# Matmuls of ones in TensorE's first waits and ahead of the last unit of the head-output projection

## The chip, the cores and the metric

One Trainium2 chip, all 8 cores, one launch. Every core runs the same program on its own 32 query tokens (the 256-token sequence is cut by query). No data passes between cores. The metric is device time in microseconds of the slowest core.

## The reference, cut to what matters

```python
D_MODEL, SEQ, DEPTH = 1024, 256, 1
def reference(x, ...):
    xn = rms_norm(x, norm1_g)
    (hq, hf, hi, hg, mq, mk, mv, mi, mf, mo, nq, nkc, nvc, nks, nvs, nkw, nvw, ng,
     rq, rk, rv, rg) = jnp.split(xn @ w_in, IN_OFFSETS, axis=-1)
    outs = (hgrn2_mixer(...), mlstm_mixer(...), nsa_mixer(...), retention_mixer(...))
    merged = sum(jax.nn.sigmoid(xn @ w_gate[m]) * (outs[m] @ w_up[m]) for m in range(4))
    x = x + merged @ w_out
    x = x + peer_ffn(rms_norm(x, norm2_g), peer_wq, peer_keys, peer_u, peer_v)
    return x
```

`peer_ffn` scores each token against 8 heads of 2 x 128 keys, takes 16 of 16384 experts per head, and gathers the experts' rows of `peer_u` and `peer_v` (4 KB each). All tensors are float32.

## The kernel before

The work has two stages. In the first, weights stream through a ring of ten slots, one *unit* (1 MB as a rule, two k-tiles or eight smaller blocks) per slot. `GROUPS` fixes their order: hf, hqrq (2 units), small, mk, mq, qh (4 units, units 6 to 9), kskw (unit 10), the gates, and so on up to wq1, 50 units in all. SyncE issues unit n at L305 once TensorE has finished unit n - 10 (semaphore `proj_full`). All units go over one hardware queue.

TensorE's program is one written-out order. `proj(name)` waits for the group's PSUM bank (`begin`), then for each unit (`unit`, L331), and multiplies. The line of a matmul tells its form: L344 (hf, mk, kcvc: 128x256 products), L351 (kskw, rk and others: the same size), L367 (mq), L382 (the query forms qh, gates, up, out, wq: four column groups of 32 columns). A float32 matmul shows in the trace as two records of MATMUL and two of weight load.

The start runs so. GpSimd fills constants (`ones`, `mean_w` and others) and sets `filled`. ScalarE squares x in four parts as they arrive (`x_squared`, L672). TensorE sums the squares over the partitions with `ones` as weights, 8 matmuls of 32 columns (L436), first all four parts with i = 0, then all four with i = 1. ScalarE copies the sums (L667), TensorE adds the quarters with `mean_w` (L440), VectorE and ScalarE make the root and VectorE scales x into `xn` (L847). Beside that TensorE begins hf on the unscaled x (L344). Group hqrq waits for all of `xn`.

After qh TensorE transposes the conv queries (`turn("mqT", ...)`, L418), projects kskw (L351), and goes on to the small score matmuls of the HGRN2 mixer (L473, L476), which need VectorE's `hg_scaled`.

The second stage is PEER. VectorE picks experts from the scores (the picks' numbers are written at L1118), GpSimd issues 64 gathers of 128 rows of 4 KB (L1225), VectorE takes dot products with the rows of u (L1161), and VectorE (L1174) and TensorE (L638) sum the rows of v.

PSUM banks: three for the projection groups, five taken in turn by the `JOBS`. Bank `xq` is that of job 4, bank `mqT` that of job 5. `xq` is first used by the kernel proper well after the start, and `mqT`'s bank was used before by `rms1p`.

Of the kernel before, what the change touches and what calls it, by code (L numbers as in the profile page):

```python
# [21 lines left out]
P = 128  # L22
T = 256
# [9 lines left out]
QUARTERS = P // NQ  # L33
# [79 lines left out]
def build(nc, x_in, consts_in, rows_in, level_in, params_in, units_in, keys_in, u_tab, v_tab, out):  # L113
# [3 lines left out]
    with ExitStack() as ctx:  # L117
# [52 lines left out]
        ones, reset = tile("ones", T), tile("reset", T)  # L170
# [149 lines left out]
        def _(pe):  # L320
# [9 lines left out]
            def unit(n, k=KD, width=256):  # L330
                pe.wait_ge(w_loaded[n % WSLOTS], 16 * (n // WSLOTS + 1))  # L331
                return wslot(n)[:, 0:k * width].rearrange("p (k n) -> p k n", k=k)

            def proj(name, queries=None, tokens=xn):
# [12 lines left out]
                elif form == "KT":  # L347
                    w = unit(u0)
                    for a in range(NT):
                        for k in range(KD):  # L350
                            last = mm(o[:, a * 256:(a + 1) * 256], xn[:, k, a * P:(a + 1) * P], w[:, k, :],  # L351
                                      start=(k == 0), stop=(k == KD - 1))
                    last.then_inc(proj_full, 1)
                elif form == "SMALL":
                    w = unit(u0, KD, SMALL_W)

                    for i in range(2):
                        for j in range(QUARTERS):
                            last = mm(o[j * NQ:(j + 1) * NQ, 0:T], w[:, 2 * j + i, :], xn[:, 2 * j + i, :],
                                      start=(i == 0), stop=(i == 1))  # L360
                    last.then_inc(proj_full, 1)
                elif form == "CONV":

                    w = unit(u0)
                    for k in range(KD):
                        for f in range(2):
                            last = mm(o[64 * f:64 * f + CONVQ, 0:P], xn[:, k, 0:CONVQ], w[:, k, f * P:(f + 1) * P],  # L367
                                      start=(k == 0), stop=(k == KD - 1))
                    last.then_inc(proj_full, 1)
                else:  # L370
                    n, rows_, width = UNITS_OF[name], 2, 1024
                    if name == "hqrq":
                        rows_, width = 4, 512
                    elif name == "qh":
                        width = H * QH_W
                    c = width // QUARTERS
                    for u in range(n):
                        w = unit(u0 + u, rows_, width)
                        for i in range(rows_):
                            k = u * rows_ + i  # L380
                            for j in range(QUARTERS):
                                last = mm(o[j * NQ:(j + 1) * NQ, 0:c], queries(k), w[:, i, j * c:(j + 1) * c],  # L382
                                          start=(k == 0), stop=(k == n * rows_ - 1))
                        last.then_inc(proj_full, 1)

            own = lambda k: xn[:, k, 0:NQ]

# [39 lines left out]

            pe.wait_ge(filled, 1)
            o = begin("rms1p")  # L430
            for i in range(2):
                for j in range(QUARTERS):
                    if i == 0:
                        pe.wait_ge(S["x_squared"], j + 1)
                    k = 2 * j + i
                    last = mm(o[j * NQ:(j + 1) * NQ, 0:T], ones[:, 0:NQ], xsq[:, k * T:(k + 1) * T],  # L436
                              start=(i == 0), stop=(i == 1))
            last.then_inc(job_full, 1)
            pe.wait_ge(*taken_by("rms1p"))
            mm(begin("rms1")[:, 0:T], mean_w, xpart, start=True, stop=True).then_inc(job_full, 1)  # L440
# [927 lines left out]
```

## Time and profile before

| | |
|---|---|
| median of 3 runs | 286.39 us (284.87 to 286.63) |
| span of the profiled execution, slowest core (6) | 285.9 us |
| the profiled execution's own time | not given apart from its span |
| spans of all cores | 279.6 to 285.9 us |
| TensorE busy (matmul), weight loads | 174.0 us, 118.3 us |
| VectorE, ScalarE, GpSimd busy | 142.4, 60.9, 72.5 us |
| moved by DMA | 88.25 MB, mean 309 GB/s |

The span is from the first to the last instruction of the slowest core. The page also gives the granted TensorE clock, as a share of full speed (1.00 is 2.4 GHz, 0.50 is 1.2 GHz). An engine's idle time costs only where nothing else is being waited for.

### The profile page before, as it was taken

How to read it: one execution, taken by the hardware profiler on the slowest of the kernel's cores; microseconds unless marked ns; L12 is line 12 of the kernel's file. 1: busy time of each engine (PE TensorE's matmuls, PEld its weight loads, DVE VectorE, ACT ScalarE, POOL GpSimd, SP SyncE). 2: the span in 40 equal slices, each digit the busy share in tenths (PEclk: the TensorE clock that was granted, in tenths of full speed). 3: DMA queues.
4: the chain of work that ended last, by engine and by line, in shares of the span. 5: the costliest groups of instructions: out<-in, count | busy, mean ns of one | idle time of the engine just before them, and what ended most of it. 6: DMA issues, size and time to landing. Idle time of an engine off the chain costs nothing.

```text
span 285.9 us, 4405 instructions; the slowest of 8 cores (279.6 to 285.9 us)
## 1 busy us (share of the span) xinstructions
PE 174.0 (61%) x1749; PEld 118.3 (41%) x1749; DVE 142.4 (50%) x375; ACT 60.9 (21%) x113; POOL 72.5 (25%) x84
## 2 busy tenths in 40 slices
PE   2799959999999939999988875000000000087245
PEld 0488717867877836777845452000000000033001
DVE  1272668578603101011251186059999985688341
ACT  3408653525022206161010121020000200000000
POOL 2000000000030000000000017747777778873000
PEclk9999975959999979888888885555555555565655
DMA  6999999999999989999979998999999999999951
GB/s 162 334 342 318 325 334 347 339 338 330 345 336 343 332 293 256 299 334 338 350 274 289 334 317 240 312 332 337 315 334 334 308 334 335 319 318 345 319 220 38
DMA packets 17788, 88.25 MB, mean 309 GB/s; under 512 B 1988, under 2 KB 2404, under 8 KB 11496
## 3 DMA queue, kind: packets, MB, share of 16 engines
q1 hardware_dynamic: 8552, 54.42, 57.5%
q0 software_dynamic: 9216, 33.56, 35.9%
q8 instruction: 14, 0.23, 0.4%
q14 instruction: 6, 0.05, 0.0%
HBM read 87.84 MB, written 0.13 MB: 308 GB/s over the span
## 4 chain that ended last, share of the span: by engine, by line
PE 44%; issue 20%; DMA 18%; DVE 11%; POOL 3%; ACT 1%; another core or an unknown queue 1%; SPq 0%; DVEq 0%; ACTq 0%
PE ps L351 17%; PE ps L382 10%; DMA mixers<-in_v_tab,mixers 8%; DMA ring<-in_units 8%; PE ps L344 5%; DVE mixers L1161 2%; POOL mixers L1225 2%; DMA xin<-in_x 2%; PE ps L418 2%; PE ps L525 2%; DVE mixers L1101 1%; PE ps L476 1%; PE ps L397 1%; POOL ring L1225 1%; PE ps L638 1%
## 5 line engine op out<-in xcount | busy, mean ns | idle before, releaser
L638 PE MATMUL ps<-mixers 128*32 128x256 f32 x72 | 8.8, 634 | 76.4 <-DVE mixers L1168 71.5
L351 PE MATMUL ps<-ring,xin 128*128 128x256 f32 x192 | 50.2, 427 | 0.5 <-DMA ring<-in_units 0.5
L351 PEld LDWEIGHTS ps<-ring,xin 128*128 128x128 f32 x192 | 41.1, 217 | 8.0 <-issue 1.1
L1225 POOL DMA_INDIRECT mixers<-in_u_tab,mixers x16 | 15.3, 956 | 90.1 <-DVE mixers L1118 85.6
L638 PEld LDWEIGHTS ps<-mixers 128*32 128x32 f32 x72 | 2.9, 158 | 81.7 <-issue 73.3
L382 PE MATMUL ps<-ring,xin 128*32 128x256 f32 (+2 forms) x384 | 23.9, 403 | 3.4 <-DMA ring<-in_units 3.4
L667 ACT ACTIVATE mixers<-ps 128x256 f32<-128x256 f32 (+7 forms) x27 | 11.2, 415 | 48.6 <-PE ps L351 18.1
L1161 DVE CUSTOM_DVE_ANT_0 mixers<-mixers 128x1024 f32<-128x1024 f32 x16 | 19.6, 1224 | 3.9 <-DVE mixers L1161 1.9
L382 PE MATMUL ps<-ring,mixers 128*32 128x256 f32 x256 | 18.9, 450 | 3.8 <-DMA ring<-in_units 3.2
L1161 DVE CUSTOM_DVE_ANT_0 mixers<-ring,mixers 128x1024 f32<-128x1024 f32 x16 | 19.6, 1225 | 2.3 <-DVE mixers L1161 1.0
L1225 POOL DMA_INDIRECT ring<-in_v_tab,mixers x16 | 19.2, 1202 | 4.9 <-issue 4.0
L1225 POOL DMA_INDIRECT mixers<-in_v_tab,mixers x16 | 17.3, 1080 | 5.8 <-issue 4.6
L1225 POOL DMA_INDIRECT ring<-in_u_tab,mixers x16 | 15.8, 985 | 7.9 <-issue 4.6
L1203 POOL TENSOR_TENSOR mixers<-mixers,psb 128x512 f32<-128x512 f32 x2 | 2.2, 1090 | 61.3 <-ACT mixers L667 61.2
L382 PEld LDWEIGHTS ps<-ring,xin 128*32 128x32 f32 x384 | 12.0, 120 | 13.1 <-DMA ring<-in_units 4.4
L638 PE MATMUL ps<-ring,mixers 128*32 128x256 f32 x64 | 10.7, 588 | 8.8 <-DMA ring<-in_v_tab,mixers 5.7
L344 PE MATMUL ps<-xin,ring 128*128 128x256 f32 x64 | 14.3, 382 | 0.2 <-DMA ring<-in_units 0.2
L382 PEld LDWEIGHTS ps<-ring,mixers 128*32 128x32 f32 x256 | 9.0, 125 | 10.8 <-DMA ring<-in_units 4.0
L344 PEld LDWEIGHTS ps<-xin,ring 128*128 128x128 f32 x64 | 12.0, 190 | 2.2 <-issue 0.7
L1174 DVE SCALAR_TENSOR_TENSOR mixers<-ring,mixers 128x1024 f32<-128x1024 f32 x8 | 10.3, 1284 | 4.0 <-DMA ring<-in_v_tab,mixers 3.8
L1174 DVE SCALAR_TENSOR_TENSOR mixers<-mixers 128x1024 f32<-128x1024 f32 x6 | 7.7, 1284 | 6.5 <-DMA mixers<-in_v_tab,mixers 5.8
L638 PEld LDWEIGHTS ps<-ring,mixers 128*32 128x32 f32 x64 | 4.4, 150 | 14.9 <-issue 7.5
(257 smaller groups left out, 234.9 us busy)
## 6 DMA issues: line engine op xcount, KB each, us to landing
ring<-in_units SPq DMA_DIRECT2D x45, 1024.0 KB, 16.1
ring<-in_units SPq DMA_DIRECT2D x4, 1036.0 KB, 25.3
mixers<-in_keys SPq DMA_DIRECT2D x2, 512.0 KB, 14.6
xin<-in_x SPq DMA_DIRECT2D x3, 256.0 KB, 6.1
csb<-in_consts SPq DMA_DIRECT2D x1, 317.0 KB, 14.6
xin<-in_x SPq DMA_DIRECT2D x1, 260.0 KB, 3.3
mixers<-in_u_tab,mixers POOLq DMA_INDIRECT x16
ring<-in_u_tab,mixers POOLq DMA_INDIRECT x16
```

Of the source, the lines that this page charges most:

```text
L344: last = mm(o[:, i * T:(i + 1) * T], w[:, k, i * P:(i + 1) * P], tokens[:, k, :], start=(k == 0), stop=(k == KD - 1))
L351: last = mm(o[:, a * 256:(a + 1) * 256], xn[:, k, a * P:(a + 1) * P], w[:, k, :], start=(k == 0), stop=(k == KD - 1))
L382: last = mm(o[j * NQ:(j + 1) * NQ, 0:c], queries(k), w[:, i, j * c:(j + 1) * c], start=(k == 0), stop=(k == n * rows_ - 1))
L397: last = mm(o[:, c:c + NQ], k[r, f, a * P:(a + 1) * P], q[r, f, :], start=True, stop=True)
L418: last = tp(o[0:src.shape[1], c:c + n], src, ident[0:n, 0:n])
L476: last = mm(o[:, c:c + NQ], h_kp[r, f, a * P:(a + 1) * P], h_qe[r, NLEV - 1, f, :], start=True, stop=True)
L525: last = mm(banks[w][c:c + BLOCKS, 0:HD], kcp[l // CMPS][r, grp, places], wcmp[r, l, :], start=(l == 0), stop=(l == CMPL - 1))
L638: last = mm(o[j * NQ:(j + 1) * NQ, 0:256], row_w[:, i, :], rows(n)[:, j * 256:(j + 1) * 256], start=(i == PE_ROWS[0]), stop=(i == PE_ROWS[ ...
L667: taken(fn(dst, bank(name) if src is None else src, ACT.Copy), name)
L1161: done(v.tensor_tensor_reduce(prod, rows(i), x2rep, 1.0, 0.0, ALU.mult, ALU.add, dots[:, i:i + 1]), S["rows_dotted"])
L1174: stt(acc, rows(n), a, acc, ALU.mult, ALU.add), S["rows_summed"])
L1225: g.indirect_dma_start(rows(n), None, u_tab if n < PICKS else v_tab, bass.IndirectOffsetOnAxis(ap=e_u[:, i:i + 1], axis=0)).then_inc(rows_ ...
```

## The change

A helper `keep_busy(n, o)` issues n float32 matmuls of `ones` (128 columns of it as weights) on `ones` (128x256) into the given bank, `start=True, stop=True`; nobody reads the result. It is called with 3 as soon as `filled` is set, with 2 after each of the first three parts of the sums of squares, and with 4 ahead of the last unit of qh (ahead of the wait for that unit's data). The 8 matmuls of the sums are reordered: both halves of a part follow each other. The bank of qh's fill is `begin("mqT")`, which adds a wait for the first job's release.

```diff
@@ proj(), query forms @@
                     for u in range(n):
+                        if name == "qh" and u == n - 1:
+                            keep_busy(4, begin("mqT"))
                         w = unit(u0 + u, rows_, width)
@@
+            def keep_busy(n, o):
+
+                for _ in range(n):
+                    mm(o[:, 0:T], ones[:, 0:P], ones, start=True, stop=True)
@@
             pe.wait_ge(filled, 1)
+            keep_busy(3, bank("xq"))
             o = begin("rms1p")
-            for i in range(2):
-                for j in range(QUARTERS):
-                    if i == 0:
-                        pe.wait_ge(S["x_squared"], j + 1)
+            for j in range(QUARTERS):
+                pe.wait_ge(S["x_squared"], j + 1)
+                for i in range(2):
                     k = 2 * j + i
                     last = mm(o[j * NQ:(j + 1) * NQ, 0:T], ones[:, 0:NQ], xsq[:, k * T:(k + 1) * T],
                               start=(i == 0), stop=(i == 1))
+                if j < QUARTERS - 1:
+                    keep_busy(2, bank("xq"))
             last.then_inc(job_full, 1)
```

## Rows read from the trace of the kernel before

**Rows 1.** The page's 40 slices: TensorE busy and granted clock, in tenths.
```profile
PE   2799959999999939999988875000000000087245
PEclk9999975959999979888888885555555555565655
```

**Rows 2.** Span and mean granted clock of two cores.
```profile
core 5: 284.4 us, clock 0.751
core 6: 285.9 us, clock 0.733
```

**Rows 3.** The chain of work that ended last, core 6: start, us, what.
```profile
12.95 8.21 PE ps L344 x32
21.18 22.39 DMA ring<-in_units
43.70 10.04 PE ps L351 x32
...
65.84 7.10 PE ps L351 x32
...
99.89 4.70 issue
...
255.96 23.57 DMA mixers<-in_v_tab,mixers
```

**Rows 4.** Timeline of TensorE, core 6: start, us, instruction, idle before and its releaser.
```profile
8.47 2.72 PE L436 MATMUL ps<-mixers 128*32 128x256 f32 x12 [1.56 <-ACT mixers L672]
...
37.50 1.08 PE L382 MATMUL ps<-ring,xin 128*32 128x259 f32 x16 [1.15 <-DMA ring<-in_units]
40.84 1.96 PE L382 MATMUL ps<-ring,xin 128*32 128x259 f32 x16 [2.26 <-DMA ring<-in_units]
42.73 0.48 PE L418 MATMUL ps<-ident,mixers 128*128 128x128 f32 x1
...
111.33 8.61 PE L351 MATMUL ps<-ring,xin 128*128 128x256 f32 x32
```

**Rows 5.** Timeline of all engines at the start, core 6.
```profile
2.06 0.10 POOL L1187 MEMSET mixers<- 128x1 f32 x1
...
8.60 0.63 ACT L672 ACTIVATE mixers<-xin 128x512 f32<-128x512 f32 x1 [0.18 <-DMA xin<-in_x]
```

**Rows 6.** Timeline of TensorE, core 2.
```profile
5.25 4.69 PE L436 MATMUL ps<-mixers 128*32 128x256 f32 x16 [5.25 <-ACT mixers L672]
...
11.01 7.07 PE L344 MATMUL ps<-mixers,ring 128*128 128x256 f32 x32
...
22.96 8.83 PE L344 MATMUL ps<-xin,ring 128*128 128x256 f32 x32 [2.14 <-DMA ring<-in_units]
```

**Rows 7.** Timeline of TensorE, core 7.
```profile
41.02 1.08 PE L382 MATMUL ps<-ring,xin 128*32 128x259 f32 x16 [1.77 <-DMA ring<-in_units]
...
44.34 8.83 PE L351 MATMUL ps<-ring,xin 128*128 128x256 f32 x32 [1.98 <-DMA ring<-in_units]
```

**Rows 8.** Stretches of core 7: length, busy of five engines, granted clock, DMA share, GB/s.
```profile
40.00:44.00 4.00, 1.34 (x17) 0.56 (x17) 3.01 (x7) 3.04 (x7) 0.00 (x0) 1.00 1.02 344
44.00:50.00 6.00, 5.66 (x19) 4.68 (x20) 5.16 (x25) 0.82 (x2) 0.00 (x0) 0.72 1.00 336
```

**Rows 9.** The same of core 6.
```profile
44.00:50.00 6.00, 6.00 (x16) 4.78 (x16) 5.29 (x21) 1.65 (x2) 0.00 (x0) 0.54 0.99 344
...
106.00:108.00 2.00, 2.00 (x33) 1.29 (x28) 0.37 (x3) 1.20 (x5) 0.00 (x0) 0.60 0.61 119
...
144.00:148.00 4.00, 3.35 (x61) 1.71 (x63) 2.46 (x8) 0.90 (x4) 0.00 (x0) 0.81 0.63 209
```

**Rows 10.** The same, 112 to 160 us, core 0 and then core 2.
```profile
112.00:160.00 48.00, 42.37 (x531) 31.41 (x534) 10.51 (x42) 11.80 (x30) 0.00 (x0) 1.00 1.00 332
...
112.00:160.00 48.00, 45.06 (x448) 31.56 (x446) 9.83 (x38) 9.49 (x24) 0.00 (x0) 0.81 0.96 316
```

**Rows 11.** Timeline of GpSimd, core 6: the first gather.
```profile
170.17 1.14 POOL L1225 DMA_INDIRECT mixers<-in_u_tab,mixers  x1 [85.55 <-DVE mixers L1118]
```

## The prediction, made before the changed kernel was run

> **What bounds the kernel now.** I read the spans first, then the page's slices, then the chain of waits, and last the timelines of TensorE on several cores. The slowest core is core 6 with a span of 285.9 us, core 5 follows with 284.4 [rows 2]. The median of the runs is 286.39 us, 0.5 above the span. No other time of the profiled execution is given, so I make the sum against the span and move the result to the median: the forecast is 286.4 plus the change of the slowest span.
>
> The chain shows three different limits. Up to 43.6 us it is the stream of weights: one entry of 22.39 us of transfer, from 21.18 us on, ends where kskw begins [rows 3]. TensorE's timeline agrees: it waits 1.15 us for the third unit of qh, 2.26 us for the fourth and 0.50 us for kskw, whose first matmul is at 43.70 us [rows 3, 4]. Whatever makes TensorE quicker ahead of that point only lengthens these waits. From 43.7 to about 165 us the chain is TensorE's own work, with one hole of 4.70 us at 99.89 us, put down to issue [rows 3]. From 170.17 us the gathers run [rows 11], and a transfer of 23.57 us that begins at 255.96 us stands close to the end of the chain [rows 3], so there the transfers bound again.
>
> The second thing to see is the clock. The slices show full clock from the start, a fall in the sixth to eighth slice, and half clock for good only from about 172 us [rows 1]. The first digits are not to be trusted: hf takes 8.21 us for 32 records on core 6 [rows 3] and 7.07 us on core 2 [rows 6], under the same printed clock, so core 6 began hf at half clock. Kskw is the same amount of work as any L351 group: 10.04 us at 43.70, against 7.10 us at 65.84 [rows 3]. In between, core 6 had 0.54 as mean granted clock from 44 to 50 us [rows 9]. So 10.04 - 7.10 = 2.94 us are lost to the clock in a place where nothing hides them. On core 7 the same group takes 8.83 us, a loss of 1.73 [rows 7].
>
> **Part 1, the first fills.** A full-clock record of this size is 7.10 / 32 = 0.222 us [rows 3], and 0.444 at half clock. keep_busy(3) is 6 records, the three calls with 2 are 12, and the sums themselves 16 as before. But the sums now come in pairs on one column group, so their four records no longer overlap with those of other groups: I count them in full, 34 records in all. They start at 2.16 us, when GpSimd's last fill ends [rows 5]. All at half clock would be 34 x 0.444 = 15.1 us, ending at 17.3; all at full clock 7.5 us, but then the last part of x holds them, whose square ends at 9.23 us [rows 5], and the last pair ends at 10.1. Core 2 shows that such a run raises the clock: 4.69 us of sums without a gap, from 5.25 us, and hf at full clock right behind [rows 6]. So I take the clock to rise between 5.5 and 9 us. With the rise at 5.5, 7.5 records are done by then (3.3 us / 0.444), the other 26.5 need 5.9 us, and the sums end at 11.4 us; with the rise at 9, 15.4 are done, 18.6 need 4.1 us, and they end at 13.1. Before, they ended at 8.47 + 2.72 = 11.19 us [rows 4]. That is 0.2 to 1.9 us later. Hf then runs in 7.1 instead of 8.21 us [rows 3, 6] and L440's two records save some 0.4 us. The sum at hf's end is between 1.3 us earlier and 0.4 us later.
>
> None of it reaches the end. Behind it stand the waits for units on core 6: 1.15 + 2.26 + 0.50 = 3.91 us [rows 4, 3]. An earlier TensorE waits longer, a later one shorter. I enter 0, with bounds of 0 and +0.3: queued behind the sums are ScalarE's copy, the root, VectorE's scaling of x and so hqrq, and a TensorE up to 2 us late would still be covered after part 2 has taken its 1.8 us out of the 3.9. Core 2 shows the one danger of being early: after a fast hf it waits 2.14 us for mk's unit, and mk then takes 8.83 us, at half clock in part; it still reached kskw at its usual time [rows 6]. That costs nothing either.
>
> **Part 2, the fill ahead of qh's last unit.** Four matmuls are 8 records, 8 x 0.222 = 1.78 us at full clock. The third unit's work ends at 37.50 + 1.08 = 38.58 us, so the fill lasts until 40.36, and the fourth unit's work began at 40.84 [rows 4]. It fits. If the clock has fallen before it begins, it takes 3.55 us, until 42.1, qh's last unit ends at 44.1 instead of 42.7, and kskw starts about 1.2 us late; but then TensorE has worked without a gap for 6 us, and kskw runs fast. The bounds of the fill's own cost are 0 and +1.2 us; I take 0. The wait in begin("mqT") is for a release of 11 us and costs nothing, and nobody but TensorE's own later work is queued behind it.
>
> What it brings depends on where the clock would have fallen. On core 6 it had fallen before the last unit of qh, which took 1.96 us instead of the 1.08 of the unit before [rows 4]. The fill stands inside the gap that preceded this. On core 7 the last unit still ran in 1.08 us and the clock was 1.00 from 40 to 44 us [rows 7, 8]; it fell after 44, to a mean of 0.72 [rows 8]. What preceded this fall was the gap behind qh: a short transpose, and then 1.98 us of waiting for kskw's unit [rows 7]. The fill stands ahead of the unit, not in this gap. So a core like 7 may gain nothing. Which pattern a core shows is a matter of where its fall lands, and I take both as about equally likely after the change, a little more for the full gain since the gap ahead is gone. Per core the gain is between 0 and 2.94 us, typically 1.7 where the clock is kept.
>
> **From kskw to the end.** After 43.7 us TensorE has no gap until 97 us. If it comes 2 to 3 us sooner, VectorE and ScalarE must keep up. Their work for the score matmuls is done by then, and what follows waits on TensorE in its turn, so I carry the whole gain. No wait for a unit is in the chain between the two L351 groups of [rows 3]. The stream must follow as well: it has a dip of 0.61 at 106 us (119 GB/s) and one of 0.63 from 144 to 148 us [rows 9], both because TensorE frees slots late. Together these are about 0.8 + 1.5 = 2.3 us of idle transfer time, and a little more around them. With an earlier TensorE they shrink. So a gain up to about 3 us can go through; beyond this the stream binds. I carry it 1 to 1 and keep 0.7 to 1 as its bounds, since the cores share memory.
>
> The hole of 4.70 us lies inside a run of 256 very short records and falls in it whatever comes first; I take it to be instructions that arrive too late, behind the weights. The change adds 52 instructions ahead of it, so it moves a little forward. Its price may change by -0.5 to +1.6 us; I enter 0.
>
> **Sum.** The slowest core matters. If core 6 keeps its clock it ends at 285.9 - 2.9 = 283.0. Core 5 then stands at 284.4 if it gains nothing and at 282.7 if it gains 1.7. With eight cores, one or two slow ones usually gain nothing: 284.4, which is 1.5 less than 285.9. The forecast is 286.4 - 1.5 = 284.9 us.
>
> The Trainium skill, TensorE: Matmul & The Clock Gate, says in part 1 that for modelling the penalty of warming up is under 1% of a typical kernel's span. By that rule all of this would be inside 1%, under 2.9 us. The trace agrees in size, since the one uncovered piece is 2.94 us at most.
>
> **The rivals.**
> (a) The forecast: part of the cores keep the clock, the slowest span falls by 0.7 to 2.2 us. Time 284.9. For it speak the two patterns of cores 6 and 7. Chance 0.50.
> (b) All slow cores keep it, and the gain reaches the end whole: 286.4 - 2.9 = 283.5, down to 282.6 if the hole shrinks too. For it speaks that TensorE is now busy for 1.8 of the 2.3 us of the longer gap. Chance 0.21.
> (c) The change doesn't do what it says: the clock falls behind qh instead of ahead of it, as on core 7, and kskw is as slow as before. Time 286.4, between 285.8 and 287. Chance 0.21.
> (d) Slower: a third level of the clock comes sooner. From 112 to 160 us core 2 runs at 0.81 and core 0 at 1.00 [rows 10]; core 6 has 0.81 too [rows 9], and its L351 group at 111.33 us takes 8.61 us instead of 7.10 [rows 4, 3], 21% more. If a busier TensorE brings 0.81 on at 64 us instead of 112, some 40 us of matmul work grow by 8.4 us; less the 2.9 gained, the time is about 292. It decides against the change once 14 us of work more fall under it (2.9 / 0.21). Against it: from 65.84 us the clock was full for 40 us of unbroken work without it [rows 1, 3]. Chance 0.08.
>
> **How the numbers follow.** The likeliest case is (a), 284.9. The low end takes in most of (b), 282.8; the high end takes in (c), 287.0; what is left out is (d) and the tail of (b), under 2 in 10. A measurement of this kernel tells about 1% from no change, that is 283.5 to 289.3 us. Faster than that: half of (b) and the lower tail of (a), 0.10 + 0.12 = 0.22. Slower: (d), 0.07. The rest, 0.71, is within 1%.
>
> **What would show it.** Step one: hf in 7.1 us on most cores, its end within 1.5 us of the old one, and the waits for qh's units as long as before or longer. Step two: eight more records, of 1.78 us in all, ahead of qh's last unit, which takes 1.08 us on all cores. Kskw's start is unchanged within the spread of the stream, and its length is 7.1 us on some cores and 8.8 on others. Step three: the first gather comes earlier by what kskw saved. The prediction is wrong if kskw is 7.1 us on all cores and the time falls by 3 us or more, if the fills end so late that kskw's start moves, if the hole at 99.9 us changes by over 1 us, or if 0.81 appears before 100 us.

## The result: 3.3% slower at the first timing, and the profile after

| | before | changed |
|---|---|---|
| median | 286.51 us | 294.82 us |
| executions | 286.39, 284.87, 286.63, 297.17, 289.45, 286.01 | 294.47, 296.57, 292.93, 295.68, 295.16, 291.93 |
| ratio, 95% interval | | 1.033 [1.027, 1.0391] |
| profiled execution | span 285.9 | time 292.93, span 291.1 |

The time was forecast at 284.9 us, between 282.8 and 287.0; it is 294.82. To read the ratios, here and below, one must know that they leave out executions in which one die is markedly longer at a lower clock, while the medians take in all. Here this lower clock is nearly the whole effect: it is in all six executions of the changed kernel, and of the six before only one (297.17 us) is as long as they are. The first three of the six times before are those that stood on record ahead of the prediction.

**Spans and clocks**, answering to [rows 2].

```profile
core 2: 276.5 us, clock 0.803
...
core 5: 277.3 us, clock 0.778
core 6: 288.1 us, clock 0.694
core 7: 291.1 us, clock 0.706
```

Cores 0 to 5 need 276.5 to 279.1 us, where before no core was under 279.6. Cores 6 and 7 alone set the time. In the other five executions the same two cores have 288.7 to 294.7 us at clocks of 0.691 to 0.708 (in two of them cores 0 and 1 are late as well).

**The slices** of core 7, 7.28 us each, to be held against [rows 1]; the last line is the mean busy share of the DMA engines.

```profile
PE   6999999999999998999998886000000011432244
...
PEclk9998888868887586888888888755555555555557
DMA  6999999999999923999969997999999999999981
```

The clock digit is 9 in the first three slices only, to 21.8 us, and then 8 at best, where before it was 9 in most slices up to the fifteenth. From 101.9 to 116.4 us the DMA share is 0.2 to 0.3: TensorE comes late to the work behind 100 us, and the likely reading is that it frees no slots for the stream. The windows of TensorE on cores 0 and 6 give the level: length of the stretch, TensorE's busy time and records, granted clock, DMA share, GB/s.

```profile
core 0: us, PE busy (x), PEclk, DMA share, GB/s
8.00:18.00 10.00, 9.47 (x41) 1.00 0.98 312
20.00:42.00 22.00, 19.18 (x233) 1.00 1.00 339
...
66.00:90.00 24.00, 24.00 (x181) 1.00 1.00 339
...
112.00:160.00 48.00, 43.76 (x505) 0.97 1.00 331
...
core 6: us, PE busy (x), PEclk, DMA share, GB/s
8.00:18.00 10.00, 9.47 (x41) 1.00 0.98 311
20.00:42.00 22.00, 22.00 (x226) 0.81 1.00 341
...
66.00:90.00 24.00, 24.00 (x158) 0.81 1.00 342
...
112.00:160.00 48.00, 46.39 (x448) 0.81 0.93 315
```

This is the main reading. The level of 0.81, that of [rows 10], is on cores 6 and 7 by 20 us and still there at 160 us; by the trace's clock records it sets in at 19 us and ends at 178 to 179 us, broken by two or three stretches of half clock of 3.4 to 6.8 us. Before, it set in at 109 to 112 us, on cores 2 to 7. Now cores 2 to 5 never have it and cores 0 and 1, up to the gathers, for at most 15 us, from 152 us on. At 0.81 TensorE has no idle time from 20 to 42 us (22.00 busy of 22.00), where core 0 has 2.82 us: the waits for units, which were to cover everything ahead of kskw, are gone there.

**TensorE's timeline**, core 2 and then core 7, answering to [rows 4, 6, 7]. L391 is the fills, L443 the sums (L436 before), L384 the query forms (L382), L534 the short records of the hole (L525); L344 and L351 are as before.

```profile
12.21 1.05 PE L443 MATMUL ps<-mixers 128*32 128x256 f32 x4
...
14.34 7.07 PE L344 MATMUL ps<-mixers,ring 128*128 128x256 f32 x32
...
37.27 1.99 PE L391 MATMUL ps<-mixers 128*128 128x256 f32 x8
40.60 1.08 PE L384 MATMUL ps<-ring,xin 128*32 128x259 f32 x16 [1.33 <-DMA ring<-in_units]
41.61 0.33 PE L425 MATMUL ps<-ident,mixers 128*128 128x128 f32 x1
43.16 7.14 PE L351 MATMUL ps<-ring,xin 128*128 128x256 f32 x32 [1.22 <-DMA ring<-in_units]
...
92.12 2.54 PE L534 MATMUL ps<-ring,mixers 64*15 64x64 f32 x166
99.49 2.74 PE L534 MATMUL ps<-ring,mixers 64*15 64x64 f32 x90 [4.83 <-issue]
...
108.16 7.17 PE L351 MATMUL ps<-ring,xin 128*128 128x256 f32 x32
```

```profile
2.21 2.93 PE L391 MATMUL ps<-mixers 128*128 128x256 f32 x6 [2.21 <-POOL mixers L1196]
5.07 1.91 PE L443 MATMUL ps<-mixers 128*32 128x256 f32 x4
6.92 1.73 PE L391 MATMUL ps<-mixers 128*128 128x256 f32 x4
...
12.66 1.05 PE L443 MATMUL ps<-mixers 128*32 128x256 f32 x4
...
14.79 7.74 PE L344 MATMUL ps<-mixers,ring 128*128 128x256 f32 x32
...
41.49 2.39 PE L391 MATMUL ps<-mixers 128*128 128x256 f32 x8
43.80 1.27 PE L384 MATMUL ps<-ring,xin 128*32 128x259 f32 x16
...
45.19 8.58 PE L351 MATMUL ps<-ring,xin 128*128 128x256 f32 x32
...
105.77 2.95 PE L534 MATMUL ps<-ring,mixers 64*15 64x64 f32 x166
110.59 2.74 PE L534 MATMUL ps<-ring,mixers 64*15 64x64 f32 x90 [1.87 <-issue]
...
118.76 8.69 PE L351 MATMUL ps<-ring,xin 128*128 128x256 f32 x32
```

Core 2 does what the prediction described, fill inside the wait and kskw in 7.14 us. On core 7 nothing waits for a unit any more: the fill's eight records take 2.39 us of TensorE's own time, kskw starts 2.03 us later than on core 2 and takes 8.58 us. The start itself varies by as much among the cores without 0.81: on core 0 kskw begins at 44.58 us, behind 1.55 us of waiting for its unit, and so no sooner than on core 6:

```profile
44.54 8.58 PE L351 MATMUL ps<-ring,xin 128*128 128x256 f32 x32
```

The first gathers of cores 2 and 7, answering to [rows 11]:

```profile
161.94 1.14 POOL L1234 DMA_INDIRECT mixers<-in_u_tab,mixers  x1 [82.22 <-DVE mixers L1127]
```

```profile
177.67 1.14 POOL L1234 DMA_INDIRECT mixers<-in_u_tab,mixers  x1 [90.03 <-DVE mixers L1127]
```

The distance of 15.73 us splits at the rows above: 2.03 up to kskw; from there to the L351 group behind the hole 73.57 (118.76 - 45.19) against 65.00 us (108.16 - 43.16), so 8.57; and from there to the gather 58.91 against 53.78, so 5.13. Against core 6 of before, with 43.70, 111.33 and 170.17 [rows 3, 4, 11], the same pieces are +1.49, +5.94 and +0.07: 7.50 us. The last piece is equal, and core 6 was at 0.81 there before, too. From first gather to the end it is 113.4 us (291.1 - 177.67) against 115.7, so 5.2 us of span are left.

### The profile page after: what moved, and what is told of

Read it like the earlier page. It is cut to its first block, busy times and chain, and to the rows that moved or that the text cites. A ratio compares the mean times of both kernels' runs of the same rounds, so it can differ in the third digit from the quotient of the medians.

```text
span 291.1 us, 4456 instructions; the slowest of 8 cores (276.5 to 291.1 us)
## 1 busy us (share of the span) xinstructions
PE 190.1 (65%) x1775; PEld 127.0 (44%) x1775; DVE 142.9 (49%) x375; ACT 60.9 (21%) x113; POOL 71.4 (25%) x84
## 4 chain that ended last, share of the span: by engine, by line
PE 57%; DMA 18%; POOL 15%; issue 6%; DVE 2%; ACT 1%; ACTq 0%; DVEq 0%; POOLq 0%
PE ps L351 18%; PE ps L384 13%; DMA mixers<-in_v_tab,mixers 9%; DMA ring<-in_v_tab,mixers 9%; PE ps L344 9%; POOL mixers L1234 8%; POOL ring L1234 6%; PE ps L391 3%; PE ps L534 2%; PE ps L425 2%; PE ps L443 2%; PE ps L647 1%; PE ps L404 1%; PE ps L485 1%; PE ps L367 1%
## 5 line engine op out<-in xcount | busy, mean ns | idle before, releaser
L351 PE MATMUL ps<-ring,xin 128*128 128x256 f32 x192 | 53.8, 450 | 0.0
L351 PEld LDWEIGHTS ps<-ring,xin 128*128 128x128 f32 x192 | 43.7, 231 | 8.5 <-issue 0.6
L647 PEld LDWEIGHTS ps<-mixers 128*32 128x32 f32 x72 | 2.1, 146 | 76.5 <-issue 57.6
L384 PE MATMUL ps<-ring,xin 128*32 128x256 f32 (+2 forms) x384 | 25.9, 433 | 0.0
L647 PE MATMUL ps<-ring,mixers 128*32 128x256 f32 x64 | 8.6, 634 | 17.6 <-DMA ring<-in_v_tab,mixers 17.6
L384 PE MATMUL ps<-ring,mixers 128*32 128x256 f32 x256 | 18.3, 434 | 2.0 <-DMA ring<-in_units 1.4
L1234 POOL DMA_INDIRECT ring<-in_v_tab,mixers x16 | 17.2, 1074 | 4.3 <-issue 4.3
L384 PEld LDWEIGHTS ps<-ring,xin 128*32 128x32 f32 x384 | 13.3, 127 | 10.4 <-issue 3.1
L344 PE MATMUL ps<-xin,ring 128*128 128x256 f32 x64 | 17.4, 440 | 0.0
L344 PEld LDWEIGHTS ps<-xin,ring 128*128 128x128 f32 x64 | 14.0, 222 | 3.0 <-issue 0.5
L384 PEld LDWEIGHTS ps<-ring,mixers 128*32 128x32 f32 x256 | 8.8, 121 | 9.0 <-DMA ring<-in_units 2.5
L647 PEld LDWEIGHTS ps<-ring,mixers 128*32 128x32 f32 x64 | 1.6, 140 | 24.6 <-DMA ring<-in_v_tab,mixers 21.3
```

Source lines behind the costliest of these rows:

```text
L344: last = mm(o[:, i * T:(i + 1) * T], w[:, k, i * P:(i + 1) * P], tokens[:, k, :], start=(k == 0), stop=(k == KD - 1))
L647: last = mm(o[j * NQ:(j + 1) * NQ, 0:256], row_w[:, i, :], rows(n)[:, j * 256:(j + 1) * 256], start=(i == PE_ROWS[0]), stop=(i == PE_ROWS[ ...
L1234: g.indirect_dma_start(rows(n), None, u_tab if n < PICKS else v_tab, bass.IndirectOffsetOnAxis(ap=e_u[:, i:i + 1], axis=0)).then_inc(rows_ ...
```

## The experiments

The experiments ran on five chips, called A to E, each with the kernel before beside the new ones. Which chip the first timing had isn't on record; the table calls it first, and it may be one of the five. Two measures go with each time. A *low pair* is a pair of cores (0,1), (2,3), (4,5) or (6,7) whose mean clock over the span is under 0.765, which is where 0.81 from about 111 us puts it (on A the profiles show short pieces of 0.81 instead, so there the count says less); its cores have some 282 to 284 us, others 278. A *long pair* is one under 0.72, where 0.81 comes much earlier; its slower core has 288 us and more. The pairs are used because in every profile that shows the level before 170 us it came to the two cores of a pair together. The other pair of the die had it at another time or not at all, or, as cores 4 to 7 before, at nearly the same time.

| chip | kernel | median us (executions) | ratio [95%] | low pairs | executions with a long pair |
|---|---|---|---|---|---|
| first | before | 286.51 (6) | | not recorded | at most 2 of 6 by time |
| first | full change | 294.82 (6) | 1.033 [1.027, 1.0391] | 9/24 | 6 of 6 |
| A | before | 286.97 (19) | | 24/76 | 0 |
| A | start fills | 289.04 (5) | none given | 8/20 | 0 |
| A | qh fill | 287.08 (11) | 1.0088 [1.0006, 1.017] | 11/44 | 0 |
| A | order only | 287.65 (11) | 1.0033 [0.9935, 1.0132] | 16/44 | 0 |
| A | fills of zeros | 285.93 (5) | none given | 4/20 | 0 |
| B | before | 287.48 (25) | | 65/100 | 2 |
| B | full change | 285.52 (10) | 0.9939 [0.9872, 1.0007] | 6/40 | 1 |
| B | start fills | 287.64 (10) | 1.0025 [0.9964, 1.0087] | 16/40 | 0 |
| B | fills of zeros | 288.84 (4) | none given | 3/16 | 2 |
| B | fill behind qh | 288.14 (10) | 0.999 [0.9925, 1.0055] | 22/40 | 1 |
| C | before | 287.37 (29) | | 65/116 | 3 |
| C | full change | 286.87 (12) | 0.9925 [0.9879, 0.9972] | 11/48 | 1 |
| C | qh fill | 286.33 (12) | 0.9948 [0.9894, 1.0001] | 10/48 | 2 |
| C | start fills | 288.9 (6) | none given | 12/24 | 0 |
| C | narrow fills | 285.63 (12) | 0.9919 [0.9874, 0.9963] | 7/48 | 1 |
| D | before | 294.8 (7) | | 18/28 | 4 |
| D | full change | 295.25 (4) | none given | 8/16 | 4 of 4 |
| D | qh fill | 295.71 (6) | none given | 13/24 | 3 |
| D | start fills | 295.98 (4) | none given | 9/16 | 3 |
| D | both fills | 298.11 (6) | none given | 14/24 | 4 |
| E | before | 287.33 (11) | | 30/44 | 0 |
| E | full change | 291.46 (6) | 1.0135 [0.9992, 1.0278] | 10/24 | 1 |
| E | qh fill | 288.97 (6) | none given | 9/24 | 0 |

### The start fills alone (chips A, B, C, D)

```diff
             pe.wait_ge(filled, 1)
+            keep_busy(3, bank("xq"))
             o = begin("rms1p")
-            for i in range(2):
-                for j in range(QUARTERS):
+            for j in range(QUARTERS):
+                pe.wait_ge(S["x_squared"], j + 1)
+                for i in range(2):
...
+                if j < QUARTERS - 1:
+                    keep_busy(2, bank("xq"))
```

> The changed kernel without the fill ahead of qh's last unit; the start fills and the reordered sums stay. Theory 1 (the start fills give all cores full clock for hf at the same moment, and on some cores the 0.81 level sets in about 16 us and holds to about 165 us): 0.81 on cores 6 and 7 from before 20 us, time 292 to 296 us. Rival (the fill ahead of qh's last unit, or its sum with the rest, brings the level): no 0.81 before 100 us, time 284 to 288 us.

> The start fills alone, as in e1, now beside the full change. If this run is made under the conditions of the first timing of the change (long 0.81 on cores 6 and 7), then theory 1 (start fills suffice) wants it to equal the full change within 1%; the rival (the qh fill is needed too) wants it at least 1.5% faster than the full change.

> The start fills alone beside the full change. Kskw 8.7 us or more on at least six cores. If the long 0.81 shows in the full change here, theory 1 wants it here too. If it doesn't show, the start fills alone are worth nothing: within 0.5% of the kernel before, and the full change is faster by what the qh fill brings.

> The start fills alone. Where the full change shows the long 0.81 here: the same here if theory 1 holds. Otherwise within 0.5% of the kernel before, with pairs of cores falling to 0.81 at about 112 us about as often as in it (44% of pairs in e6 and e11, 60% in the kernel before).

Measured: 289.04, 287.64, 288.9 and 295.98 us; the one ratio is 1.0025 [0.9964, 1.0087]. TensorE's timeline of core 3, chip A:

```profile
14.93 7.07 PE L344 MATMUL ps<-mixers,ring 128*128 128x256 f32 x32
...
42.22 1.96 PE L382 MATMUL ps<-ring,xin 128*32 128x259 f32 x16 [2.17 <-DMA ring<-in_units]
44.11 0.48 PE L423 MATMUL ps<-ident,mixers 128*128 128x128 f32 x1
45.41 8.91 PE L351 MATMUL ps<-ring,xin 128*128 128x256 f32 x32 [0.82 <-DMA ring<-in_units]
```

Hf is quick (7.07 us), and then the waits of 2.17 and 0.82 us for units take everything back; qh's last unit is still slow (1.96) and kskw takes 8.91 us. On all but three of the 32 cores profiled it takes 8.7 us or more. So the start fills bring nothing that can be measured, as predicted. They don't by themselves bring the long 0.81 either: on A cores 6 and 7 had it only in short pieces (22 to 34, 68 to 73 us), on B and C from 113 to 114 us. On D it came to cores 2 and 3 at 67 us. So on A neither expectation of the first run came true: not the long level of theory 1, and not the rival's "no 0.81 before 100 us".

### The fill ahead of qh's last unit alone (chips A, C, D, E)

```diff
+                        if name == "qh" and u == n - 1:
+                            keep_busy(4, begin("mqT"))
                         w = unit(u0 + u, rows_, width)
```

> The kernel before with the fill ahead of qh's last unit alone. Theory 1: no 0.81 before 100 us; hf is at half clock at first as in the kernel before; kskw takes 7.1 us on some cores and about 8.8 on the others; time 283.5 to 286.5 us. Rival (the qh fill matters for 0.81): 0.81 on some cores from 40 to 60 us on, time 290 us or more.

> The qh fill alone beside the full change. Kskw 7.15 us on three to five cores and 8.7 to 8.8 on the rest. If the full change shows the long 0.81 here and the start fills cause it: hardly any execution at 0.70 here, time within 1% of the kernel before or better. If the full change shows none: this kernel within 0.5% of it.

> The qh fill alone. Where the full change shows the long 0.81 here, this tells whether the start fills are needed for it: if they are, hardly any execution near 0.70 here. Where it doesn't, within 0.5% of the full change.

> The qh fill alone in the same job. On a prone chip: if the start fills add to the early 0.81, a smaller share of executions below 0.72 than in the full change, and where it comes it comes at about 64 us and not at 22 us, as in e14 against e13. On one that isn't: within 0.5% of the full change, and 0.3 to 1% below the kernel before.

Measured: 1.0088 [1.0006, 1.017] on A, 0.9948 [0.9894, 1.0001] on C; 295.71 us on D beside 294.8 of the kernel before, 288.97 on E beside 287.33. Kskw took 7.14 to 7.15 us on three, five, seven and three of the eight cores. So on kskw this fill alone does the work of the change, and what it brings to the whole is between +0.9% and -0.5% from chip to chip. On D the profile caught 0.81 from 64 us on, on the pair of cores 4 and 5:

```profile
core 4: us, PE busy (x), PEclk, DMA share, GB/s
20.00:56.00 36.00, 33.97 (x352) 1.00 1.00 338
66.00:90.00 24.00, 24.00 (x160) 0.81 1.00 340
112.00:160.00 48.00, 46.39 (x426) 0.80 0.91 291
```

This core's span is 292.1 us, those of cores 0 to 3 are 276.6 to 278.6. The stretch from 66 us is the one on which the prediction relied for full clock. No start fills are in this kernel, so they aren't needed for it. On this chip no fill at all is needed: the kernel before has long pairs in four of seven executions.

### The order of the sums alone (chip A)

```diff
-            for i in range(2):
-                for j in range(QUARTERS):
-                    if i == 0:
-                        pe.wait_ge(S["x_squared"], j + 1)
+            for j in range(QUARTERS):
+                pe.wait_ge(S["x_squared"], j + 1)
+                for i in range(2):
```

> The reordered sums of squares alone, no fill anywhere. Theory 1: the start is at half clock, no early 0.81, kskw 8.7 to 10 us on all cores as before, time 286 to 287 us. Rival (the order of the sums, not the fills, raises the clock before hf): hf takes 7.1 us on most cores and 0.81 comes early, 292 us or more.

Measured: 1.0033 [0.9935, 1.0132], kskw in 8.4 to 9.6 us. In the time the order neither costs nor brings anything that can be measured. But hf, expected at half clock, ran in 7.07 to 7.42 us on seven of the eight cores, as here on core 2:

```profile
13.36 7.17 PE L344 MATMUL ps<-mixers,ring 128*128 128x256 f32 x32 [0.86 <-DMA ring<-in_units]
```

On the same chip, with the old order and the qh fill, seven of eight cores took 8.27 to 9.52 us, and in all profiles with the old order hf took 7.07 us on 6 of 56 cores. So hf's full clock goes with the order of the sums, without any start fill, and hf ends earlier this way: at 19.84 us in the mean of the cores, against 21.48 before and 21.34 in the full change. That is the first half of the rival, and it brings no time either. Even here cores 6 and 7 had 0.81 early for short times (19 to 26, 69 to 74 us), with no fill in the kernel: the level isn't a matter of the fills alone.

### Fills of zeros (chips A, B)

```diff
             def keep_busy(n, o):
-                for _ in range(n):
-                    mm(o[:, 0:T], ones[:, 0:P], ones, start=True, stop=True)
+                for _ in range(2 * n):
+                    mm(o[:, 0:P], pTc, pTc, start=True, stop=True)
```

Here pTc still holds zeros, and twice as many matmuls of half the width stand for each fill; the diff is against the full change.

> The whole change, but each fill multiplies zeros by zeros, as twice as many matmuls of half the columns: the same time on TensorE. The results of the fills are read by nobody, so the output is unchanged. Theory 1 in its plain form (what counts is that hf and all behind it run at full clock on all cores at once): as the changed kernel, 292 to 296 us with 0.81 before 20 us on cores 6 and 7. Rival (what the fills multiply counts, the ones load the array): hf still in 7.1 us, but no 0.81 before 100 us, time 281 to 285 us.

> The change with fills of zeros by zeros, as in e4, beside the full change (output unchanged, as nobody reads the fills). If what the fills multiply counts: at least 1.5% faster than the full change, and 0.81 later or shorter. If only the full clock at hf counts: equal to the full change within 1%.

Measured: 285.93 us on A (before 286.97), where kskw took 7.14 to 7.15 us on seven of eight cores and the best execution, 280.77 us, is the shortest of the study; 288.84 on B, with two executions of four (292.43, 295.62) in which a pair fell below 0.72. On B kskw took 7.14 to 7.15 us on seven of eight cores, too. So a fill of zeros keeps the clock from the half level as well, and doesn't keep a pair from the long 0.81; that it is the ones in the fills that bring it has no support in this. These 14 of 16 cores are more than the full change has, with 20 of 40 in its five profiles. Whether the zeros do that or the doubled number of matmuls (2.05 us in place of 1.99) isn't separated.

The Trainium skill, TensorE: Matmul & The Clock Gate, part 1, says that the 13/16 limit is driven by current and that operands all zero or all one don't trip it. No run here contradicts this, since each of these kernels also multiplies real data from 14 us on, and the kernel before, with no fill, has the level as well.

This kernel also shows what the hole at 99.9 us is. Core 0, chip A:

```profile
98.93 1.86 PE L534 MATMUL ps<-ring,mixers 64*15 64x64 f32 x116 [1.25 <-issue]
...
105.92 5.11 PE L384 MATMUL ps<-ring,xin 128*32 128x256 f32 x57 [3.98 <-issue]
```

The hole stands behind record 191 of the 256 before and with the order alone, 183 with the qh fill, 174 with the start fills, 175 with both late fills, and 166 with the full change. Each record goes with a weight load, so the 25 records by which the full change moves it are 50 instructions, and 52 were added; the qh fill's 16 move it by 8 records. It keeps its size (3.4 to 5.5 us), but for cores 6 and 7 of the full change at the first timing and on D, late at 0.81, where it is 0.9 to 1.9 us. With twice as many fills it splits, here 1.25 and 3.98 us, behind record 140 and into the group behind. It is a place in the instruction stream, not in the work.

### The full change again (chips B, C, D, E)

The kernel is the changed one, unedited.

> The changed kernel itself again, beside the variants on one chip, since the four variants so far showed the 0.81 level only in short stretches (7 to 13 us) on cores 4 to 7, where the changed kernel had it from 19 to 178 us. Theory A (all of the change is needed for the long 0.81): 0.81 on cores 6 and 7 for over 100 us, time 292 to 296 us, over 1% above the others. Theory B (the length of the 0.81 stretches belongs to the chip or the moment of the run, not to the change): short stretches here too, time 283 to 289 us, no worse than the kernel before by more than 1%.

> The changed kernel once more, on whatever chip this job gets. So far: 6 of 6 executions with cores 6 and 7 at a mean clock of about 0.70 where it was first timed (294.8 us), 1 of 10 in e5 (285.5 us). Theory A2 (the change brings the long 0.81 on some chips and not on others): either nearly all executions at 0.70 on one pair of cores and over 2% slower, or hardly any and 0 to 1% faster. Theory B2 (the first timing was a passing condition of its chip, and the kernel before would have shown the same then): the share of executions at 0.70 is like that of the kernel before in the same job.

> The changed kernel on a fourth job. If this chip is like the first one: cores 6 and 7 (or another pair) at a mean clock of about 0.70 in most executions and the time at 292 to 296 us. If it is like those of e5 and e9: under 10% of executions so, and the time 0.5 to 1% below the kernel before.

> The changed kernel in a fifth job, with more executions, beside the kernel before on the same chip. On a chip prone to the early 0.81 (as in e13): the share of executions with a pair of cores below 0.72 is higher than in the kernel before (10 of 10 against about half so far), and the time equal or up to 3% slower. On one that isn't (as in e5, e9): both under 20%, and the time 0.5 to 1% below the kernel before. Rival, that the change never matters for it: equal shares on a prone chip too.

Measured: 0.9939 [0.9872, 1.0007] on B, 0.9925 [0.9879, 0.9972] on C, 295.25 us on D beside 294.8 for the kernel before, and 1.0135 [0.9992, 1.0278] on E. Spans on B:

```profile
core 6: 283.4 us, clock 0.783
core 7: 278.5 us, clock 0.785
```

and on D:

```profile
core 6: 286.7 us, clock 0.714
core 7: 293.7 us, clock 0.699
```

On B no core's record has 0.81 at all. On D it is the first timing again, cores 6 and 7 at 0.81 from 22 to about 179 us. But there the kernel before is as long: four of its seven executions have a long pair, six are over 291 us, and the two medians are 0.45 us apart. Of the three ratios only that on C has an interval that leaves out 1. So the same kernel is some 0.7% faster, equal, or slower, by which chip it is on and whether a pair falls early.

### The fill behind qh (chip B), and both fills (chip D)

```diff
             turn("mqT", [zmq])
+            keep_busy(4, begin("hg0"))
             proj("kskw")
```

The first has no other fill; the second has the fill ahead of qh's last unit too.

> No start fills, the order of the sums as before, and the fill of 4 moved behind the transpose of the conv queries, ahead of the wait for kskw's unit, where cores 2 and 7 of the kernel before idled before their clock fell. If the gap behind qh decides on the clock at kskw: kskw in 7.1 to 7.5 us on at least six cores, unless the clock had fallen in the gap ahead of qh's last unit, and the time 0.5 to 2 us below the kernel before. Rival (the fall is then in the gap ahead of qh's last unit, and the fill runs at half clock and delays kskw): kskw 8.7 us or more on half of the cores, starting up to 1.5 us after its unit, no gain.

> No start fills; the fill ahead of qh's last unit and the one behind the transpose together. Kskw 7.1 us on all cores. If the fill ahead is what makes the pairs fall to 0.81 less often at about 112 us (20% of pairs against 60%): as seldom here, and the time at or below that of the qh fill alone. Rival (what helps is that the cores no longer run in step, since kskw takes 7.15 us on some and 8.8 on others): as often as in e8 (55%), and the time that of the kernel before.

The timeline of core 4 under the first, and then, for core 0, the window of its L351 records alone (matmuls, weight loads, clock, DMA share, GB/s):

```profile
39.94 1.08 PE L382 MATMUL ps<-ring,xin 128*32 128x259 f32 x16 [1.70 <-DMA ring<-in_units]
40.95 0.33 PE L423 MATMUL ps<-ident,mixers 128*128 128x128 f32 x1
41.11 1.89 PE L389 MATMUL ps<-mixers 128*128 128x256 f32 x8
43.45 7.14 PE L351 MATMUL ps<-ring,xin 128*128 128x256 f32 x32 [0.44 <-DMA ring<-in_units]
```

```profile
43.00:53.00 10.00, 7.07 (x32) 6.07 (x32) 1.00 1.00 340
```

In this place the fill does on all eight cores what the fill ahead of the last unit does on three to seven: kskw takes 7.07 to 7.26 us everywhere (on core 2 the fill itself ran slow, 3.03 us, and kskw began at 45.25, 1.8 us after core 4). The time is still that of before, 0.999 [0.9925, 1.0055], and the 0.5 to 2 us expected don't show. Part of what kskw saves is given back ahead of it: seven of the eight cores no longer wait for kskw's unit, and kskw begins at 44.86 us in the mean of the cores, against 43.96 before and 43.99 in the full change beside it. It ends at 51.96 against 53.05 us, so 1.1 us of gain are left, 0.4%, and the interval can't show that. In the full change beside it kskw ends at 51.97 us, the same. What differs from the full change beside it is the low pairs: 22 of 40, hardly fewer than before (65 of 100), against 6 of 40. Both fills on D, with kskw in 7.07 to 7.14 us on all eight cores, gave 298.11 us with 4 of 6 executions with a long pair, and 282.76 us in the one execution with no low pair at all.

### Narrow fills (chip C)

```diff
-                    mm(o[:, 0:T], ones[:, 0:P], ones, start=True, stop=True)
+                    mm(o[0:NQ, 0:T], ones[:, 0:NQ], ones, start=True, stop=True)
```

> The whole change with fills of 32 columns of weights in place of 128 (the fills' results are read by nobody, so the output is unchanged): the same number of records and the same time, a quarter of the array. If the clock only asks whether TensorE is busy: hf in 7.1 us and kskw as in the full change. If the load of the fills brings the 0.81 level on: fewer executions at 0.70 than the full change has in this job. Rival: no difference from the full change, within 0.5%.

Measured: 0.9919 [0.9874, 0.9963], with 7 low pairs of 48 and one execution with a long pair. Hf took 7.07 to 7.17 us on six cores and kskw 7.14 us on three, where the full change beside it has four. In the time a fill on 32 columns of the array is worth as much as one on 128: this is the best ratio of the study, not to be told from the full change's 0.9925 beside it.

## Why the prediction was wrong

**The start fills: right.** They were entered at 0 because waits for units stand behind them. Alone, with the reordered sums, they gave 1.0025, with the waits of 2.17 and 0.82 us still there. One size was off: the sums ended at 13.26 us (core 2, 12.21 + 1.05 in its timeline) to 13.71 (core 7), beyond the 11.4 to 13.1 worked out. Four records in one column group take 1.05 us also once the clock is up, 0.26 each and not 0.222. Hf ended 0.25 us later than on core 6 of before on core 2 (14.34 + 7.07 against 21.16), within the bounds, and 1.4 us later on core 7, beyond them.

**The qh fill: right on the six cores with full clock.** It takes 1.99 to 2.00 us; on three of them a wait for the unit is left behind it, on three it fills the wait whole. Kskw's start is unmoved (43.96 us in the mean of all eight cores, before and after), and its length is 7.14 us on four cores, 8.83 and 10.02 on the others, so "7.1 us on some cores and 8.8 on others", as written. On cores 6 and 7 nothing waited any more, and the fill took 2.39 us. What of it moved kskw can't be read: kskw began there at 44.54 and 45.19 us, within the 42.79 to 45.61 of before. (The prediction puts all of this inside 1%, under 2.9 us; its own largest piece, 2.94 us, is 1.03% of 285.9.)

**The hole: right where the clock was.** It moved forward (from behind record 191 to behind 166) and kept its size on cores 0 to 5 (4.40 to 5.00 us). On core 7 it is 1.87 us, and on core 6 0.91, where TensorE comes to it 13.65 us later than on core 2 (105.77 and 92.12, for core 7); that is 2.8 us or more below core 6 of before, where the bound was -0.5. A change of over 1 us was one of the prediction's own signs of being wrong, and 0.81 before 100 us was another.

**From kskw to the end: right in kind.** On the six undisturbed cores the first gather came at 161.7 to 165.3 us.

**The step that failed is the weight of rival (d)**, "slower: a third level of the clock comes sooner". It was given 0.08 and left out of the range, on this argument: "from 65.84 us the clock was full for 40 us of unbroken work without it". The rows give less than that: the work is unbroken up to the hole at 99.89 us, so for 34 us, and it is one execution on one chip. The level set in at 19 us on cores 6 and 7, in the profiled execution, and their mean clocks say the same of the other five. Rival (d) was priced at 40 us of work from 64 us, +8.4, for about 292; the pieces above give 8.57 us from kskw to the L351 group behind the hole between a core with it and one without, and 292.93 us for the profiled execution. So the level and about its price were on the page, and its chance was wrong. That the price fits so well is in part luck: the level came 45 us sooner than assumed, and in the 8.57 us some 11.5 us of longer work stand against 3.0 us of shorter hole. In the terms of the sum, what was entered at nothing measured +5.2 us on the slowest span (291.1 against 285.9), where -1.5 was forecast.

What would have given rival (d) more? [Rows 10] already showed core 2 with the level and core 0 without (in the whole trace cores 2 to 7 against 0 and 1), at the same work, which says that work alone doesn't decide. And the one execution of before that took 297 us was seen only afterwards; three times within 1.8 us had been taken for the whole spread. On chips A to E the kernel before, unchanged, ran between 282.51 and 298.02 us.

**Is it the change or the chip?** The chip has a part in it; a part of the change isn't shown. Count executions over 291 us: full change 6 of 6 on the first chip (before 1 of 6), 4 of 4 on D (6 of 7), 4 of 6 on E (3 of 11), 1 of 10 on B (3 of 25), 1 of 12 on C (3 of 29). If the change had no influence, a split as at the first timing would have a chance of 7/924, under 1%. But three of the six times before were known ahead of the others; if they were made at another moment, only three stand beside the changed kernel, and the chance is 7/84, 8%. On E it is 14%, and by the clock, long pairs in 1 of 6 against 0 of 11, there is even less to see. On B, C and D there is no sign of it, and the four later chips together have 10 long executions of the full change where 8.4 would be expected if the kernel didn't matter. So chips differ, D has long pairs in the kernel before as well, at the same time, and that the change made the level come at the first timing fits that timing and rests on it alone. The guess of (d), that a busier TensorE brings it, is not shown: no experiment isolated it, since the level from 19 us on, beside a before that stays without it, didn't come back with the parts run side by side: on D before has long pairs already.

What the parts do show on D is the time of the onset: 22 us in the full change, 64 to 68 us with the qh fill, the start fills or both late fills. With one profile each this is a hint that both fills together bring it forward, not more; the kernel before wasn't profiled on D, so the onset of its own long pairs isn't known.

The Trainium skill, TensorE: Matmul & The Clock Gate, part 1, says of the 13/16 limit that it takes the whole die. The traces say otherwise: cores 4 and 5 were at 1.00 through 66 to 90 us with cores 6 and 7 at 0.81 (0.80 for core 7 on D), in the first profile and in that of the full change on D, and in every profile that shows it before 170 us it came to cores in pairs.

**And where did the forecast hold?** On B and C, where long pairs are rare, the full change is at 0.9939 and 0.9925; the forecast of case (a) was 0.995. But that case took the gain to come from kskw, and against the one profile of before kskw's end moved by only 1.1 us on B and 1.4 on C in the mean of the cores, 0.4 to 0.5%, with 0.6 and 0.75% measured; the fill behind qh has the same end of kskw and no visible gain. The kernels with a gain are those with few low pairs, which the prediction didn't foresee. So the agreement there is in part luck.

## What to carry to other kernels

Ask of a clock level what it depends on before taking one execution as proof that it stays away: look at all cores of the profile, and at the spread of many executions of the unchanged kernel, since a level that some cores have and others don't is not settled by the work alone. Here a filler matmul kept the clock up most surely in the gap directly ahead of the work that counts, but where it fills the wait whole it delays that work (by 0.9 us here); it could be narrow or of zeros, and it was worth at most the slow start of that work. A change worth 0.7% needs timing on several chips: this one measured 1.033, 0.9939, 0.9925, 1.0135, and on D equal medians.

## What the runs showed of the hardware

- Before 170 us the 0.81 level comes to pairs of cores, (0,1), (2,3), (4,5), (6,7), not to a die as a whole. Outside chip A, where it comes before 115 us it stays, once there (from 19 us at the earliest), to the end of the projections (168 to 182 us), with stretches of half clock in between, and these also where TensorE shows no idle time (core 7 of the changed kernel from 59 to 63 us: 4.00 busy of 4.00, at a mean of 0.55). On A it came in pieces of 2 to 13 us in every kernel profiled, and no long pair was seen.
- At about 109 to 114 us it comes to some pairs and not to others. On B, C and E together the kernel before had 160 low pairs of 260 (62%), the full change 27 of 112 (24%), the qh fill 19 of 72 (C and E), the start fills 28 of 64 (B and C), the fill behind qh 22 of 40 (B). The fill ahead of qh's last unit thus goes with fewer low pairs there. Why isn't settled, nor whether it holds elsewhere: on A the qh fill had 11 of 44 and the kernel before 24 of 76, and on D, with the fill, 13 of 24 and 14 of 24 were low, and 18 of 28 before. A rival was that cores out of step, kskw being short on some only, help; with both fills kskw is short on all, but D, where all kernels are alike, can't tell.
- A low pair costs some 4 to 6 us of span and a long one 10 to 15. An execution of the full change without any low pair took 282.0 to 285.8 us, of the kernel before 283.5 to 287.2.
- A run of 512 short instructions has a hole of mostly 3.4 to 5.5 us whose place moves nearly one for one with the instructions issued ahead of it: 16 more move it from behind record 191 to 183, and 52 more to 166 (25 records, 50 instructions).
